# The inverse square roots of ten head norms on GpSimd, between two VectorE steps

## What was changed

The thirteen steps between the sum and the scaling leave VectorE. GpSimd does fourteen chained steps in their place, with two buffers of its own. The sum stays in the unit behind the block; the scaling (`hm`) becomes an EARLY step of the next unit and waits for GpSimd. GpSimd's part stands in its program at the sum's unit, behind that unit's other steps.

```diff
--- before.py
+++ after.py
@@ -186,7 +186,9 @@
     k = block_end("qm1") + 4
     memory_attention(1, (k, k + 2, k + 2, k + 4), (k + 5, k + 5, k + 8, k + 8), (k + 6, k + 12))
     for n in HEAD_NORMS:
-        at(block_end("dtq1" if n == "qm0" else n) + 1, ("hn", n))
+        e = block_end("dtq1" if n == "qm0" else n)
+        at(e + 1, ("hn", n))
+        at(e + 2, ("hm", n))
     input_transposes(U_FFN1 - 1, 3)
 
 
@@ -194,9 +196,9 @@
 
 
 
-NO_BANK = ("gate", "silu", "seg", "segm", "pn", "dt", "memnorm", "sps", "zd", "hn")
-
-EARLY, MIDDLE = ("seg", "pn", "zd", "sps", "hn"), ("segm",)
+NO_BANK = ("gate", "silu", "seg", "segm", "pn", "dt", "memnorm", "sps", "zd", "hn", "hm")
+
+EARLY, MIDDLE = ("seg", "pn", "zd", "sps", "hn", "hm"), ("segm",)
 USES = {s: i for i, s in enumerate(s for u in sorted(PLAN) for s in PLAN[u] if s[0] not in NO_BANK)}
 
 NAT = {"qm0": ("hT", "qm0", 1), "B": ("xb", 0, 1), "C": ("xb", 1, 1), "xs0": ("xb", 2, 1),
@@ -261,6 +263,7 @@
         da, cs, ecs, dte = cols(2 * HEADS), cols(2 * HEADS), cols(HEADS), cols(HEADS)
         ssq_x, rstd_x = cols(2), [cols(2) for _ in range(5)]
         ssq8, r8, v8, h8, t8 = cols(8), cols(8), cols(8), cols(8), cols(8)
+        hv8, ht8 = cols(8), cols(8)
         ssqy, ry = cols(8), cols(8)
         mx, sums, rsum = cols(4), cols(8), cols(2)
         gq_scaled = cols(1)
@@ -566,6 +569,29 @@
                 yg = y[:, c, g * GW:(g + 1) * GW].rearrange("p (h n) -> p h n", n=HP)
                 nc.gpsimd.tensor_tensor(yg, yg, each(d_b[:, heads_of(0, g)], HP), ALU.mult).then_inc(S("skip"), 1)
 
+            made = [0]
+
+            def link(ins):
+                made[0] += 1
+                ins.then_inc(S("pool_seq"), 1)
+                pool.wait_ge(S("pool_seq"), made[0])
+
+            def head_rsqrt(name):
+
+                g = nc.gpsimd
+                i = HEAD_NORMS.index(name)
+                pool.wait_ge(S("head_ssq"), i + 1)
+                link(g.tensor_scalar(hv8, ssq8, 1.0 / P, EPS, ALU.mult, ALU.add))
+                link(g.tensor_scalar(r8.bitcast(I32), hv8.bitcast(I32), -0.5, float(0x5f3759df), ALU.mult, ALU.add))
+                for n in range(3):
+                    link(g.tensor_tensor(ht8, r8, r8, ALU.mult))
+                    link(g.tensor_tensor(ht8, ht8, hv8, ALU.mult))
+                    link(g.tensor_scalar(ht8, ht8, -0.5, 1.5, ALU.mult, ALU.add))
+                    last = g.tensor_tensor(r8, r8, ht8, ALU.mult)
+                    if n < 2:
+                        link(last)
+                last.then_inc(S("head_rstd"), 1)
+
             def diag_mask(v):
                 return nc.gpsimd.tensor_tensor(v, v, whole(tlt[:], 2), ALU.mult)
 
@@ -574,6 +600,8 @@
                     kind = step[0]
                     if kind == "seg":
                         scan_inputs(step[1], step[2])
+                    elif kind == "hn":
+                        head_rsqrt(step[1])
                     elif kind == "yo":
                         g = step[1]
                         wait_read(pool, ("yd", g, 1))
@@ -1097,7 +1125,9 @@
                     read(step, v.tensor_tensor(w, w, T(step)[:, 0:2 * n].rearrange("p (h t) -> p h t", t=n),
                                                ALU.subtract))
                 elif kind == "hn":
-                    head_norm(step[1])
+                    head_sums(step[1])
+                elif kind == "hm":
+                    head_scale(step[1])
                 elif kind == "sps":
                     dve.wait_ge(S("sp_hi"), step[1] // 2 + 1)
                     v.tensor_tensor(sp_parts[1][:], spb[:], sp_parts[0][:].bitcast(F),
@@ -1108,11 +1138,13 @@
                     read(step, v.tensor_tensor(oT_lo1[:, h, :], T(step)[:, 0:SEQ],
                                                oT_hi1[:, h, :].bitcast(F), ALU.subtract))
 
-            def head_norm(name):
+            def head_sums(name):
+                dve.wait_ge(S("squares"), HEAD_NORMS.index(name) + 1)
+                v.reduce_sum(ssq8, sq[:].rearrange("p (h n) -> p h n", n=P), axis=AX.X).then_inc(S("head_ssq"), 1)
+
+            def head_scale(name):
                 i = HEAD_NORMS.index(name)
-                dve.wait_ge(S("squares"), i + 1)
-                link(v.reduce_sum(ssq8, sq[:].rearrange("p (h n) -> p h n", n=P), axis=AX.X))
-                rsqrt(r8, ssq8, 8, P, S("head_rstd"), i + 1)
+                dve.wait_ge(S("head_rstd"), i + 1)
                 b = natb(name)[:].rearrange("p t (h n) -> p (t h) n", n=P)
                 v.tensor_tensor(b, b, each(r8, P), ALU.mult).then_inc(S("nat_normed"), 1)
```

## The program it belongs to

```python
def _rmsnorm(x, g):
    xf = x.astype(jnp.float32)
    y = xf * lax.rsqrt(jnp.mean(xf * xf, axis=-1, keepdims=True) + EPS)
    return (y * g.astype(jnp.float32)).astype(x.dtype)

def _memory_attention(q, mem_n, w_kv, q_g, k_g):       # in both layers, 4 heads
    q = _rmsnorm(q.reshape(b, s, MEM_HEADS, MEM_HEAD_DIM), q_g)
    k, v = jnp.split(mem_n @ w_kv, 2, axis=-1)
    k = _rmsnorm(k.reshape(b, m, MEM_HEADS, MEM_HEAD_DIM), k_g)
    ...                                                # softmax(q k^T) v

def _sb_mix(h, ...):                                   # layer 1, 12 heads
    q, k, v, q_mem = jnp.split(h @ w_in, [SB_WIDTH, 2 * SB_WIDTH, 3 * SB_WIDTH], axis=-1)
    q = _rmsnorm(q.reshape(shp), q_g)
    k = _rmsnorm(k.reshape(shp), k_g)
    ...                                                # stick-breaking weights, times v

for i in range(DEPTH):
    x = x + mix(_rmsnorm(x, mix_norm_g[i]), mem_n)
    x = x + _swiglu(_rmsnorm(x, ffn_norm_g[i]), w_gate_up, w_down)
```

## The kernel as it stood

| | us |
|---|---|
| time, median of 3 runs (816.99 to 819.0) | 817.62 |
| profiled execution: its span | 813.9 |
| PE busy | 804.6 (99%) |
| DVE (VectorE) busy | 541.0 (66%) |
| ACT (ScalarE) busy | 437.1 (54%) |
| POOL (GpSimd) busy | 67.1 (8%) |

### Profiler output for the unedited kernel

One profiled execution on the slowest core, in us unless ns is written; L12 is line 12 of the kernel. 1 busy time (PEld: TensorE's weight loads), 2 busy tenths in 40 slices (PEclk: granted clock), 3 DMA queues, 4 the chain that ended last, 5 costly groups with the idle time before them and its releaser, 6 DMA issues.

```text
span 813.9 us, 9750 instructions
## 1 busy us (share of the span) xinstructions
PE 804.6 (99%) x3858; PEld 673.4 (83%) x3858; DVE 541.0 (66%) x744; ACT 437.1 (54%) x518; POOL 67.1 (8%) x80
## 2 busy tenths in 40 slices
PE   8999999999999999999999999999999999999998
PEld 7788888888888888888888888888888888888886
DVE  5778889997758655555347878578667655554442
ACT  5667775466536544444326576667653744445330
POOL 4000013540000000000000000113330000000000
PEclk9999999999999999999999999999999999999999
DMA  6755466453446656555555544443444556564551
GB/s 192 284 162 186 138 221 214 150 169 108 157 154 206 189 174 205 172 189 184 182 204 168 194 155 157 154 155 104 155 156 155 179 184 198 169 202 170 192 207 52
DMA packets 85260, 141.38 MB, mean 174 GB/s; under 512 B 3374, under 2 KB 50640, under 8 KB 85216
## 3 DMA queue, kind: packets, MB, share of 16 engines
q1 hardware_dynamic: 84224, 139.60, 51.9%
q10 hardware_dynamic: 608, 1.06, 0.3%
q0 software_dynamic: 384, 0.11, 0.1%
HBM read 139.68 MB, written 1.07 MB: 173 GB/s over the span
## 4 chain that ended last, share of the span: by engine, by line
PE 80%; DVE 12%; ACT 4%; issue 2%; DMA 1%; SPq 0%; DVEq 0%; ACTq 0%
PE acc L1182 24%; PE acc L1184 24%; PE acc L1183 24%; DVE lo L899 4%; PE bank L1179 4%; DVE zs L980 2%; DMA raw<-in_ssd_w_in 1%; ACT hi L602 1%; DVE seg L1000 1%; DVE seg L1008 1%; PE bank L1374 1%; PE bank L1352 1%; DVE hg L1000 1%; ACT zs L602 1%; PE bank L1364 1%
## 5 line engine op out<-in xcount | busy, mean ns | idle before, releaser
L899 DVE TENSOR_TENSOR lo<-raw,hi 128x2048 fp32r<-128x2048 f32 (+1 forms) x130 | 295.0, 2275 | 135.7 <-ACT hi L602 135.6
L602 ACT ACTIVATE hi<-raw 128x2048 fp32r<-128x2048 f32 (+1 forms) x130 | 245.0, 1886 | 68.8 <-DMA raw<-in_ffn_w_down 47.2
L1182 PE MATMUL acc<-lo,aT_hi 128*128 128x512 f32 (+1 forms) x672 | 264.6, 394 | 4.3 <-DVE lo L899 3.4
L1184 PE MATMUL acc<-hi,aT_lo 128*128 128x512 f32 (+1 forms) x672 | 259.6, 386 | 0.0
L1183 PE MATMUL acc<-hi,aT_hi 128*128 128x512 f32 (+1 forms) x672 | 259.1, 386 | 0.0
L1182 PEld LDWEIGHTS acc<-lo,aT_hi 128*128 128x128 f32 x672 | 126.7, 189 | 28.8 <-DVE lo L899 2.0
L1184 PEld LDWEIGHTS acc<-hi,aT_lo 128*128 128x128 f32 x672 | 126.5, 188 | 25.8
L1183 PEld LDWEIGHTS acc<-hi,aT_hi 128*128 128x128 f32 x672 | 126.7, 189 | 24.0
L1182 PE MATMUL acc<-lo,uT_hi 128*128 128x512 f32 x176 | 68.7, 391 | 0.0
L1184 PE MATMUL acc<-hi,uT_lo 128*128 128x512 f32 x176 | 68.5, 389 | 0.0
L1183 PE MATMUL acc<-hi,uT_hi 128*128 128x512 f32 x176 | 68.5, 389 | 0.0
(11 more groups left out here) (200 smaller groups left out, 868.2 us busy)
## 6 DMA issues: line engine op xcount, KB each, us to landing
raw<-in_ffn_w_gate_up SPq DMA_DIRECT2D x88, 512.0 KB, 4.7
raw<-in_ffn_w_down SPq DMA_DIRECT2D x22, 1024.0 KB, 4.8
raw<-in_sb_w_in SPq DMA_DIRECT2D x20, 1024.0 KB, 5.0
raw<-in_ssd_w_in SPq DMA_DIRECT2D x16, 1024.0 KB, 5.2
raw<-in_mem_w_kv SPq DMA_DIRECT2D x8, 1024.0 KB, 4.9
raw<-in_ssd_w_out SPq DMA_DIRECT2D x8, 1024.0 KB, 4.8
raw<-in_sb_w_out SPq DMA_DIRECT2D x8, 1024.0 KB, 4.8
seg<-cs_rows SPq DMA_DIRECT2D x6, 384.0 KB, 4.8
```

Of the source, the lines that this page charges most:

```text
L602: return nc.scalar.activation(out_, in_, func, **k)
L899: v.tensor_tensor(lo[w % RING][:, 0:n], raw[w % RING][:, 0:n], hi[w % RING][:, 0:n].bitcast(F), ALU.subtract).then_inc(lo_ready, 1)
L1182: mm(ps, stat_hi, mov_lo, start=first, stop=False)
L1184: return mm(ps, stat_lo, mov_hi, start=False, stop=last)
```

## Timing with the edit

New time over old: 1.0262, so slower.

The kernel with the change takes 838.12 us (median of 4 runs, 836.1 to 839.06) against 817.31 us for the kernel before (4 runs). The ratio is 1.0262, with a 95% interval of 1.0236 to 1.0288: it is slower by 21 us. The prediction was 817.8 us with a range of 815.8 to 820.8.

A forecast was written before the change was run, and what follows sets the result against it. The prediction took TensorE to bound the kernel. With 0.3 us gained on its path and 0.5 us lost to late transposes and masks, it forecast 817.8 us, between 815.8 and 820.8.

The forecast's parts named there:

- TensorE bounds the kernel: Around the norms: TensorE sets the time, busy 18.00 us around the first norm and 169.42 of 170 us around seven.
- Its work has to slip by more than a unit before TensorE feels it: VectorE's split runs up to three units ahead, so VectorE delays under a unit would not reach TensorE.
- the later scaling still precedes the transpose at the end of that unit: At the norms, including km1, q1 and q2: the moved scaling would still come before TensorE's transpose.
- The saving: Thirteen VectorE steps removed per norm, 2.65 us each norm, 26 us in all; say 0.3 us on TensorE's path.
- GpSimd's chain: Fourteen chained GpSimd steps between sum and scaling, 0.2 to 0.3 us each with the wait, 3 to 4 us a norm.
- The queue: At km1, q1 and q2 GpSimd reaches the roots behind its add or masks; VectorE may wait 2 to 4 us.
- the case for slower: Scaling waits behind add and masks; TensorE stops about 1 us at four norms, 821.5 us; slower by over 0.3%: 0.21.

## Looking back

### Why the prediction was wrong

**Main cause.** The kernel takes 21 us more because TensorE waits for scaled blocks that come too late. The change takes the roots from an engine that had them ready 2.65 us after the sum to one that delivers them 5.9 to 13 us after it, while TensorE's transpose of the scaled block has a fixed place in its program. TensorE waited 13.5 us for scaled blocks where it had waited for none. The largest part is q1 and q2, the second and third block of queries in layer 1's own attention: GpSimd's roots stood in its program behind two masks of the attention, which waited for ScalarE and TensorE of the same unit, so they began 8.0 us after the sum at q1 and 9.3 us after it at q2. TensorE stood 4.1 us at each of the two, and the granted clock behind the waits fell to 0.57 and 0.59 over 4 us. With only these two chains put ahead of the masks the kernel took 824.7 us, ratio 1.0103 against 1.0262: 13 of the 21 us. About 1.7 of these 13 are a lower clock behind another norm, k1, that was gone in that run too. With all ten chains first the ratio was 1.0076. Of the 6.2 us left then, 3.1 us are the scaling's later place, shown with VectorE making the roots (ratio 1.0038), and 3.1 us are GpSimd's latency without the queue. GpSimd's work by itself is not the cause: with the same chains made on it a second time, for nobody, the kernel before took 817.46 us, ratio 1.0015.

**"TensorE bounds the kernel": right, and misused.** It was busy for 99% of the span before. From that, and from VectorE's lead of up to three units, the prediction took that VectorE's losses come out of slack. A full TensorE says that little is to be gained, not that nothing can be lost.

**"Its work has to slip by more than a unit before TensorE feels it": the step that failed.** The three units (1 MB pieces of the weights) of lead are those of the weights' split, and the waits for its result lo did stay nearly the same (3.4 us before, 3.8 after). The scaled blocks have no such lead: in the kernel before they were ready 0.9 us before their transposes at k1, the second block of keys, and 6.9 us at q2. The change made them 3.3 us later at seven norms, 9.7 at q1 and 11.0 at q2. Their transposes stand behind the products of the second unit after the block; the change moved the scaling into that same unit and put a longer chain ahead of it. That "the later scaling still precedes the transpose at the end of that unit" did not hold at six norms.

**The saving: right.** Thirteen steps went from VectorE, 26 us with the gaps between them and 21.8 us of busy time; splits and scalings took 3.8 us longer, and VectorE's busy time fell by 18.4 us. The scalings' part of that, 1.4 us, comes of their later place beside GpSimd's masks and adds and not of the roots: with VectorE making the roots, in the same late place, they were as long, 1.35 us on average. That the saving is worth little was right as well: 12 us less on VectorE, by leaving out two Newton iterations in the kernel before, gave 2.1 us.

**GpSimd's chain: the step sized right, the chain not.** The estimate was 0.2 to 0.3 us a step and 3 to 4 us in all; measured were 0.28 us and 3.9 us. It was laid beside a split of 2.3 us as if both ran at once. They don't: at seven norms a step that met the split took 2.1 to 2.2 us, and up to thirteen others came behind it. So VectorE was idle for 35.3 us at the ten scalings, 3.5 us each, where 1 to 2 us were forecast for some and 2 to 4 for three.

**The queue: seen and not followed.** The prediction names that at q1, q2 and km1 (the memory keys of layer 1) GpSimd comes late to the roots, behind masks or an add, and gives VectorE 2 to 4 us of wait for it. VectorE's wait was 4.2 us at q1 and q2 and 3.5 at km1. But the sum gave 0.5 us of TensorE's time for all late transposes and masks; measured were 13.5 us of waits for scaled blocks. The forecast was 817.8 us, and the case for slower gave 1 us at four norms, 821.5 us. TensorE's wait was 4.1 us at two norms, 2.4 at k1, and 0.8 to 1.2 at the other three. The lower clock behind such waits, 5.1 us in the profiled execution, was not in the sum at all.

**A later expectation failed too.** In a run with GpSimd's roots made first and the scaling put back right behind the sum, GpSimd's steps were all short; 817 to 822 us were expected and 827.55 us measured, 11.6 us over the kernel before. VectorE was held 1.3 us longer at each of ten norms, and nearly all of it came out in the time. 2.4 us of the growth are not assigned.

### What to carry to other kernels

Moving a short dependent chain to an idle engine is judged by when its result comes, not by the time it takes off the busy engine: follow the receiving engine's program order to whatever stands ahead of the chain and what that waits for. Find for each result the consumer with a fixed place in its own order, and count the slack of that result, not that of the best buffered stream: the trace of the kernel before has it, from the end of the producer to the start of the consumer. Where the bounding engine is 99% busy, a saving elsewhere can be worth little (2 of 12 us here) while a delay is paid nearly in full (11.6 us for 13).

### What the runs showed of the hardware

- GpSimd's steps of 128x8 take 0.20 us alone. Beside a wide VectorE tensor_tensor with both inputs in SBUF they end one for each of VectorE's instructions: 2.13 and 2.12 us beside two splits, 1.09 us beside a scaling of 1.22 us. VectorE's split took 2313 ns with them and 2306 ns without. Beside VectorE's own steps of 128x8 GpSimd's took 0.20 to 0.24 us.
- The roles can turn: the scalings of q1 and q2 took 1.73 us and not 1.23 us, with a mask of GpSimd under way at the same time.
- Equal idle times of TensorE did not always cost clock. Behind 2.37 us of waiting at k1 the change's kernel ran at 0.57 for 4 us, and behind 2.38 us at the same norm the kernel with all roots first ran on at 1.00. Why is not shown. The two windows, the change's first:

```profile
488.00:492.00 4.00, 3.29 (x12) 0.57 0.69 252
```

```profile
485.00:489.00 4.00, 3.17 (x19) 2.91 (x20) 3.93 (x5) 2.49 (x4) 0.00 (x0) 1.00 0.70 254
```

(The first window is of PE alone.) A wait of 4.1 us was followed by the lower clock at both places where it occurred.
